# The last four experts of a decoder layer: weight units regrouped, and the work behind them done in column slices

## The chip, the cores and the metric

One core of a Trainium2 chip runs the kernel; its five engines (TensorE, here PE; VectorE, DVE; ScalarE, ACT; GpSimd, POOL; SyncE, SP) and sixteen DMA engines work side by side and meet on semaphores. The metric is the device time of one execution in microseconds (us), 605.56 us for the kernel before (median of three runs, 604.98 to 605.88).

## The reference, cut to what matters

All values are 32-bit floats. There are 256 tokens (two tiles of 128) of width 1024. The change concerns the end of the mixture of experts and the gated embedding behind it:

```python
x = x + hier_moe(rms_norm(x, g_ffn), ...)     # 4 groups x 8 experts, top-1 group, top-2 experts in it
x = x + (p @ w_ple) * sigmoid(rms_norm(x, g_ple) @ w_ple_gate)        # w_ple_gate: 1024 x 1024
out = rms_norm(x, g_final)
# inside hier_moe, for every expert:
a = h @ w_gate[e];  u = h @ w_up[e]           # 1024 -> 512
hid = silu(a) * u * gates[e]
y = y + hid @ w_down[e]                       # 512 -> 1024
```

## The kernel before, in words

The 32 experts are worked through in eight quads of four. Each expert has 32 slots for the tokens routed to it, so that the four experts of a quad fill the 128 partitions: expert e owns partitions 32e to 32e+31 of the accumulator, and a "strip" matmul (weights of 32 columns) serves one expert.

A quad takes 12 weight units of 2 MB: four of `w_gate`, four of `w_up`, four of `w_down`. They pass through a ring of eight slots (`ring`). SP issues every load, in order; before each it waits until PE has counted the slot as free (`ring_free`). A "whole" unit holds one expert's whole matrix, 16 KB in one piece for each partition. A unit "by part" holds a quarter of all four experts' matrices, four pieces of 4 KB for each partition. `comes_by_part` (L251) says which form a unit has: in the last quad the gate and up units are whole, the four down units come by part.

For a quad PE gathers the routed tokens (L1173, a matmul with the selection matrix), multiplies them with the gate units and then with the up units (L1192 for whole units, L1162 for units by part), turns the product (L1249), multiplies it with the down units into two banks of PSUM, and adds the result to the sum over all quads in banks 0 to 3 with a scatter matmul (L1274). ACT and DVE scale, multiply and copy between these steps. With whole units all four must have landed before the first product; a unit by part can be used as soon as it has landed. Between the parts of the last down PE runs 20 recorded filler matmuls (`stay_warm(5, 10)`, L1263).

After the last quad comes the tail. ACT and DVE copy the sum x out of the banks (L551, L867), PE turns x into 16 blocks (L922), ACT and DVE scale them into `gateT` (L427, L662), and PE multiplies `gateT` with `w_ple_gate` in five pieces (`PIECES`, L73; matmuls at L1309): token tile 0 in two pieces of 512 columns, token tile 1 in pieces of 512, 256 and 256. Each piece has all eight contraction chunks in a row. Behind a piece ACT takes the sigmoid (L563), DVE multiplies and adds (L881, L882), and ACT squares and sums for the last norm (L406). When a token tile is complete, ACT takes the root (L421), DVE inverts (L656) and scales (L898), and SP stores (L384). Token tile 0 is stored while PE works on tile 1. Each engine runs its instructions in the order of the code; the order is written out by hand.

## Time and profile before

| | us |
|---|---|
| three runs, median | 605.56 |
| the profiled execution's own time | 604.51 |
| its span, first to last instruction | 602.7 |
| PE busy in the span | 452.9 (75%) |
| ACT busy | 84.6 (14%) |
| DVE busy | 68.5 (11%) |

The span is what an argument from the profile works with; 1.81 us lie outside it. PE and the DMA engines take turns as the bound: the page's chain of work that ended last is PE for 53% and DMA for 39% of the span, and the DMA engines are at nine tenths or more of their time from about 135 us to 560 us, at 425 GB/s for the most part. After 565 us they have nothing left to load, and PE is at nine tenths to the end of its work.

### The profile page before, as it was taken

The numbers are of one execution on the slowest core, as the hardware profiler recorded it, in microseconds if no ns is written. First come the engines' busy times: TensorE is split into PE (matmuls) and PEld (weight loads), VectorE is DVE, ScalarE is ACT, GpSimd is POOL, SyncE is SP. The second block draws the span as 40 slices with busy tenths as digits, with TensorE's granted clock in tenths as the row PEclk, the third lists the DMA queues.
The fourth block names the chain that finished last, engine by engine and source line by source line (L and its number), as shares of the span: only waits on it lengthen the run. The fifth ranks groups of instructions, "written<-read, shape, count | busy, mean of one in ns | idle before, by whom it ended". The sixth has DMA issues, their size and how long they took to land.

```text
span 602.7 us, 6252 instructions
## 1 busy us (share of the span) xinstructions
PE 452.9 (75%) x2652; PEld 223.3 (37%) x2652; DVE 68.5 (11%) x195; ACT 84.6 (14%) x206; POOL 21.1 (3%) x39
## 2 busy tenths in 40 slices
PE   8999999998858664667557744875388439759995
PEld 8886555552322141214112411241124113314544
DVE  2002221440100000000000000000000000000233
ACT  5002133630010001000000000000000000000553
POOL 0107102000000000000000000000000000000000
PEclk9999999999987788868887878877788688779999
DMA  9996958559999999999999999999999999999401
GB/s 343 385 337 262 390 238 313 234 178 413 422 425 426 430 429 423 434 423 430 428 423 432 428 424 434 426 427 430 425 426 430 424 428 430 427 409 413 181 12 58
DMA packets 29209, 223.75 MB, mean 371 GB/s; under 512 B 4888, under 2 KB 5568, under 8 KB 18304
## 3 DMA queue, kind: packets, MB, share of 16 engines
q1 hardware_dynamic: 27616, 217.87, 87.0%
q0 software_dynamic: 1568, 5.52, 2.6%
q8 instruction: 19, 0.31, 0.2%
q14 instruction: 6, 0.05, 0.0%
HBM read 222.32 MB, written 1.06 MB: 371 GB/s over the span
## 4 chain that ended last, share of the span: by engine, by line
PE 53%; DMA 39%; issue 2%; DVE 2%; SPq 2%; ACT 2%; DVEq 0%; ACTq 0%
DMA ring<-in_w_down 17%; PE psum L1192 15%; DMA ring<-in_w_up 13%; DMA ring<-in_w_gate 9%; PE psum L951 7%; PE psum L1162 6%; PE psum L1309 5%; PE psum L995 4%; PE psum L1173 3%; PE psum L932 3%; PE psum L1274 2%; PE psum L955 2%; SPq L346 2%; PE psum L1094 1%; DVE qk_area L844 1%
## 5 line engine op out<-in xcount | busy, mean ns | idle before, releaser
L1192 PE MATMUL psum<-ring,bias_area 128*32 128x512 f32 x1216 | 172.3, 722 | 121.2 <-DMA ring<-in_w_up 51.7
L1192 PEld LDWEIGHTS psum<-ring,bias_area 128*32 128x32 f32 x1216 | 45.0, 128 | 222.0 <-issue 219.4
L951 PE MATMUL psum<-hT,ring 128*128 128x256 f32 x192 | 42.0, 380 | 0.9 <-ACT hT L427 0.9
L1173 PEld LDWEIGHTS psum<-pool_area,h_sb 128*128 128x128 f32 x256 | 34.5, 214 | 18.7 <-issue 18.7
L1173 PE MATMUL psum<-pool_area,h_sb 128*128 128x128 f32 x256 | 36.5, 302 | 3.8 <-issue 3.8
L951 PEld LDWEIGHTS psum<-hT,ring 128*128 128x128 f32 x192 | 36.3, 190 | 6.4 <-ACT hT L427 1.1
L1274 PE MATMUL psum<-qk_area,pool_area 128*128 128x512 f32 x64 | 29.4, 601 | 7.2 <-DVE qk_area L844 7.2
L1162 PE MATMUL psum<-ring,bias_area 128*32 128x512 f32 x272 | 31.8, 596 | 2.2 <-ACT bias_area L532 1.4
L995 PE MATMUL psum<-ring,hT 128*128 128x512 f32 x64 | 29.6, 598 | 0.0
L1309 PE MATMUL psum<-ring,bias_area 128*128 128x512 f32 (+1 forms) x80 | 27.7, 507 | 0.0
L427 ACT ACTIVATE bias_area<-psum,gains 128x128 f32<-128x128 f32 x40 | 11.4, 369 | 112.5 <-PE psum L1173 112.2
L932 PEld LDWEIGHTS psum<-hT 128*128 128x128 f32 x132 | 18.8, 220 | 15.3 <-issue 14.3
L932 PE MATMUL psum<-hT 128*128 128x128 f32 x132 | 22.3, 318 | 1.1 <-DVE hT L642 1.1
L842 DVE TENSOR_TENSOR bias_area<-attn_area,psum 128x512 f32<-128x512 f32 x8 | 5.5, 688 | 151.3 <-PE psum L1192 141.2
L535 ACT COPY qk_area<-psum 128x512 f32<-128x512 f32 x8 | 4.7, 586 | 124.5 <-PE psum L1192 102.4
L844 DVE COPY qk_area<-psum 128x512 f32<-128x512 f32 x8 | 5.5, 692 | 138.9 <-PE psum L1192 113.9
L1274 PEld LDWEIGHTS psum<-qk_area,pool_area 128*128 128x128 f32 x64 | 11.5, 189 | 25.7 <-issue 22.2
L532 ACT COPY bias_area<-psum 128x512 f32<-128x512 f32 x8 | 4.7, 586 | 115.9 <-PE psum L1249 115.9
L1309 PEld LDWEIGHTS psum<-ring,bias_area 128*128 128x128 f32 x80 | 15.1, 190 | 12.3 <-issue 11.5
L995 PEld LDWEIGHTS psum<-ring,hT 128*128 128x128 f32 x64 | 11.3, 190 | 11.0 <-issue 11.0
L1162 PEld LDWEIGHTS psum<-ring,bias_area 128*32 128x32 f32 x272 | 7.8, 109 | 18.6 <-issue 15.1
L955 PE MATMUL psum<-ring,hT 128*128 128x512 f32 x32 | 14.2, 595 | 0.0
(168 smaller groups left out, 273.2 us busy)
## 6 DMA issues: line engine op xcount, KB each, us to landing
ring<-in_w_down SPq DMA_DIRECT2D x32, 2048.0 KB, 18.8
ring<-in_w_gate SPq DMA_DIRECT2D x31, 2048.0 KB, 19.2
ring<-in_w_up SPq DMA_DIRECT2D x30, 2048.0 KB, 18.5
ring<-in_w_in SPq DMA_DIRECT2D x3, 2048.0 KB, 17.5
ring<-in_w_out SPq DMA_DIRECT2D x2, 2048.0 KB, 9.9
ring<-in_w_ple_gate SPq DMA_DIRECT2D x2, 2048.0 KB, 18.4
ring<-in_w_in SPq DMA_DIRECT2D x2, 1024.0 KB, 7.5
x_sb<-in_x SPq DMA_DIRECT2D x2, 512.0 KB, 3.8
```

Of the source, the lines that this page charges most:

```text
L346: sp.dma_start(unit(position % RING), w[bass.ds(quad0 + q, 1), part][0]).then_inc(arrived[position % RING], 16)
L427: last = act.activation(dest[:, c, :], psum[:, bank, P * c:P * c + P], ACT.Copy, scale=gains[:, which, first_chunk + c:first_chunk + c + 1])
L844: dve.tensor_copy(down_sb[:, 512:1024], psum[:, 7, :]).then_inc(s["down_vec"], 1)
L932: last = pe.matmul(psum[:, bank, 0:P], filler, filler, start=True, stop=True)
L951: return pe.matmul(psum[:, chunk_bank[m], half:half + SEQ], w[c // 2][:, c % 2, P * m:P * m + P], hT[:, c, :], start=(c == 0 and m % 2 == ...
L955: return pe.matmul(psum[:, 6 + t, :], hT[:, c, t * P:(t + 1) * P], w[c // 2][:, c % 2, 1024:1536], start=(c == 0), stop=(c == 7), skip_gro ...
L995: last = pe.matmul(psum[:, 2 * t + half, :], mixT[:, c, t * P:(t + 1) * P], w_c[:, 512 * half:512 * half + 512], start=first_one, stop=las ...
L1162: last = pe.matmul(psum[SLOTS * e:SLOTS * e + SLOTS, bank, :], lhsT[:, SLOTS * e:SLOTS * e + SLOTS], w_u[e][part], start=start, stop=stop, ...
L1173: last = pe.matmul(psum[:, 6 + half, P * (c % 4):P * (c % 4) + P], eighths(h_sb, t, c), select[:, t, :, :], start=(t == 0), stop=(t == 1))
L1192: last = pe.matmul(psum[SLOTS * e:SLOTS * e + SLOTS, bank, :], lhsT[:, SLOTS * e:SLOTS * e + SLOTS], slots[e][:, lo:lo + 512], start=start ...
L1274: last = pe.matmul(psum[:, 2 * t + half, :], scatterT[:, t * P:(t + 1) * P], down_sb[:, 512 * half:512 * half + 512], start=False, stop=False,
L1309: last = pe.matmul(psum[:, bank, 0:hi - lo], gateT[:, c, t * P:(t + 1) * P], w_g[c // 4][:, c % 4, lo:hi], start=(c == 0), stop=(c == 7))
```

## The change

It concerns the last quad and the tail only, and the rest of the program keeps its order.

- The last quad's up units come by part instead of whole.
- Its down units come as four column slices: slice s holds columns 256s to 256s+255 of all four experts' `w_down`, 16 pieces of 1 KB for each partition (2 MB).
- `w_ple_gate` comes as four slices of rows, 1 MB each with one piece of 8 KB for each partition. Slice s holds the rows that meet columns 256s to 256s+255 of x. SP issues down and gate slices in turn.
- The sum of the first seven quads is copied out of the banks before the last quad. The last quad's down is then done slice by slice: strips of 256 columns (`down_slice`), a copy by ACT, the scatter (`add_slice`), an addition into x by DVE, four transposes (`turn_slice`), two scalings by ACT.
- The product with `w_ple_gate` is done slice by slice too: for each s all five pieces get two of their eight chunks (`open_slice`), each piece in a bank of its own, and the down, add and turn of slice s+1 stand behind the first, second and third piece of slice s.
- The squares for the gate's norm are taken by slice, both token tiles' factors are computed at once, and the tail's tables and squares are in another order. The product of x with the last gain for a half of tile 1 moves from DVE to POOL.
- The fillers between the parts of the down are gone, and the gather of the last quad stands as one ahead of its gate product.

```diff
-PIECES = ((0, 0, 512, 0), (0, 512, 1024, 1), (1, 0, 512, 2), (1, 512, 768, 3), (1, 768, 1024, 0))
+PIECES = ((0, 0, 512, 0), (0, 512, 1024, 1), (1, 0, 512, 2), (1, 512, 768, 3), (1, 768, 1024, 7))
+SLICES, SLICE = 4, 256
+LAST_QUAD = [("gate", e) for e in range(QUAD)] + [("up", i) for i in range(4)]
+for piece in range(SLICES):
+    LAST_QUAD += [("down", piece), ("ple", piece)]
...
+        sliced_down = a["w_down"][0].rearrange("g (q e) (c p) (s n) -> (g q) s p (e c) n", e=QUAD, p=P, s=SLICES)
...
+            for kind, part in LAST_QUAD:
+                position = last_position(kind, part)
+                slot = position % RING
+                sp.wait_ge(ring_free, position + 1)
+                if kind == "gate":
+                    sp.dma_start(unit(slot), whole_gate[quad, part]).then_inc(slot_in[slot], 16)
+                elif kind == "up":
+                    sp.dma_start(expert_unit(slot), w_up[quad, part]).then_inc(slot_in[slot], 16)
+                elif kind == "down":
+                    sp.dma_start(unit(slot).rearrange("p (r n) -> p r n", n=SLICE), sliced_down[quad, part]
+                                 ).then_inc(slot_in[slot], 16)
+                else:
+                    sp.dma_start(unit(slot)[:, 0:2 * D], w_ple_gate[part]).then_inc(slot_in[slot], 16)
...
+            for s in range(SLICES):
+                act.wait_ge(slice_ps, s + 1)
+                act.copy(down_sb[:, SLICE * s:SLICE * s + SLICE], psum[:, 6, 0:SLICE]).then_inc(slice_act, 1)
+                act.wait_ge(turned_ps, 8 + s + 1)
+                for c in range(2):
+                    last = act.activation(gateT[:, 2 * s + c, :], psum[:, 5, SEQ * c:SEQ * c + SEQ], ACT.Copy,
+                                          scale=gains[:, 2, 2 * s + c:2 * s + c + 1])
+                last.then_inc(turned_act, 1)
...
+            open_piece(0)
+            for n in range(1, len(PIECES)):
+                open_piece(n)
+                if n == len(PIECES) - 1:
                     load_table(ACT.Sqrt)
+                square_piece(n - 1)
+            square_piece(len(PIECES) - 1)
+            for t in range(TILES):
+                root_of(3, t)
...
+            for t in range(TILES):
+                scale = invert(3, t)
+                for half in range(t, 2):
+                    dve.scalar_tensor_tensor(out=half_of(h_sb, t, half), in0=half_of(x_sb, t, half), scalar=scale,
+                                             in1=g_final[:, 512 * half:512 * half + 512], op0=ALU.mult,
+                                             op1=ALU.mult).then_inc(final_out, 1)
...
-                        if i and stage == "last":
-                            stay_warm(5, 10)
...
+            def down_slice(s):
+                rows = arrived_last("down", s).rearrange("p (e c n) -> p e c n", e=QUAD, c=4)
+                for c in range(4):
+                    for e in range(QUAD):
+                        last = pe.matmul(psum[SLOTS * e:SLOTS * e + SLOTS, 6, 0:SLICE],
+                                         hiddenT[:, c, SLOTS * e:SLOTS * e + SLOTS], rows[:, e, c, :],
+                                         start=(c == 0), stop=(c == 3), skip_group_check=True)
+                last.then_inc(slice_ps, 1)
+            def add_slice(s):
+                pe.wait_ge(slice_act, s + 1)
+                if s:
+                    pe.wait_ge(x_sliced, s)
+                for t in range(TILES):
+                    last = pe.matmul(psum[:, 4, SLICE * t:SLICE * t + SLICE], scatterT[:, t * P:(t + 1) * P],
+                                     down_sb[:, SLICE * s:SLICE * s + SLICE], start=True, stop=True)
+                last.then_inc(slice_added, 1)
+            def turn_slice(s):
+                pe.wait_ge(x_sliced, s + 1)
+                if s:
+                    pe.wait_ge(turned_act, 4 + s)
+                for c in range(2):
+                    for t in range(TILES):
+                        last = pe.transpose(psum[:, 5, SEQ * c + P * t:SEQ * c + P * t + P], pairs(x_sb, t, 2 * s + c),
+                                            ident)
+                last.then_inc(turned_ps, 1)
+            def open_slice(s, piece):
+                w_g = arrived_last("ple", s)
+                pe.wait_ge(turned_act, 4 + s + 1)
+                t, lo, hi, bank = PIECES[piece]
+                for c in range(2):
+                    last = pe.matmul(psum[:, bank, 0:hi - lo], gateT[:, 2 * s + c, t * P:(t + 1) * P],
+                                     w_g[:, D * c + lo:D * c + hi], start=(s + c == 0),
+                                     stop=(s == SLICES - 1 and c == 1), skip_group_check=True)
+                if s == SLICES - 1:
+                    last.then_inc(open_ps, 1)
+            down_slice(0)
+            add_slice(0)
+            turn_slice(0)
+            pe.wait_ge(copied_act, TILES)
+            for s in range(SLICES):
+                for piece in range(len(PIECES)):
+                    open_slice(s, piece)
+                    if s + 1 < SLICES and piece < 3:
+                        (down_slice, add_slice, turn_slice)[piece](s + 1)
```

On PE, the program before has after the last parts of the down (`ring,bias_area`, 32 columns of weights) the scatter, the turning of x and then each piece's eight chunks in a row:

```order
L1162 MATMUL psum<-ring,bias_area 32x512 x7
L932 MATMUL psum<-hT 128x128 x10
L1162 MATMUL psum<-ring,bias_area 32x512 [waits slot_in2]
L1162 MATMUL psum<-ring,bias_area 32x512 x7
L1274 MATMUL psum<-qk_area,pool_area 128x512 [waits m_down_vec,m_down_act]
L1274 MATMUL psum<-qk_area,pool_area 128x512 x3
L922 MATMUL psum<-consts,x_sb 128x128 [waits summed]
L922 MATMUL psum<-consts,x_sb 128x128 x3
...
L1309 MATMUL psum<-ring,bias_area 128x512 [waits slot_in3,turned_vec]
L1309 MATMUL psum<-ring,bias_area 128x512 x3
L1309 MATMUL psum<-ring,bias_area 128x512 [waits slot_in4,turned_act]
L1309 MATMUL psum<-ring,bias_area 128x512 x3
```

Eight of its twelve rows are the end of the last quad; the product stands behind all of them. The program after has at the same place, from the first slice of the down on (L1406 down, L1417 scatter, L1428 turning, L1438 product with `w_ple_gate`):

```order
L1406 MATMUL psum<-ring,bias_area 32x256 [waits slot_in7,m_hidT_sb]
L1406 MATMUL psum<-ring,bias_area 32x256 x15
L1417 MATMUL psum<-qk_area,pool_area 128x256 [waits slice_act]
L1417 MATMUL psum<-qk_area,pool_area 128x256
L1428 MATMUL psum<-consts,x_sb 128x128 [waits x_sliced]
L1428 MATMUL psum<-consts,x_sb 128x128 x3
L1438 MATMUL psum<-ring,bias_area 128x512 [waits turned_act,slot_in0,copied_act]
L1438 MATMUL psum<-ring,bias_area 128x512
L1406 MATMUL psum<-ring,bias_area 32x256 [waits slot_in1]
L1406 MATMUL psum<-ring,bias_area 32x256 x15
L1438 MATMUL psum<-ring,bias_area 128x512 [waits turned_act,slot_in0]
L1438 MATMUL psum<-ring,bias_area 128x512
```

The product with `w_ple_gate` has moved ahead of three of the four down slices, and the rows repeat in this pattern for the later slices.

On SP, the last loads before, after the whole gate units:

```order
L346 DMA ring<-in_w_gate 128x4096 [waits ring_free] x4
L346 DMA ring<-in_w_up 128x4096 [waits ring_free] x4
L342 DMA ring<-in_w_down 128x4x1024 [waits ring_free] x4
L378 DMA ring<-in_w_ple_gate 128x2x2048 [waits ring_free] x2
L384 DMA out_x<-h_sb 128x512 [waits final_out] x2
```

And after (L397 up, L399 down slice, L402 gate slice, the last row a store of the result):

```order
L395 DMA ring<-in_w_gate 128x4096 [waits ring_free] x4
L397 DMA ring<-in_w_up 128x4x1024 [waits ring_free] x4
L399 DMA ring<-in_w_down 128x16x256 [waits ring_free]
L402 DMA ring<-in_w_ple_gate 128x2048 [waits ring_free]
L399 DMA ring<-in_w_down 128x16x256 [waits ring_free]
L402 DMA ring<-in_w_ple_gate 128x2048 [waits ring_free]
...
L407 DMA out_x<-h_sb 128x512 [waits final_out] x2
```

Four parts and two units of gate weights have become eight loads in turn, with pieces of 1 KB in the down slices.

On ACT, the end of the program before (L563 sigmoid, L406 square, L421 root, L397 a table load):

```order
L563 ACTIVATE h_sb<-psum,rstd 128x512 [waits inverted,gate_logits_ps]
L406 ACTIVATE attn_area,sum_sq<-x_sb 128x512 [waits squared,final_x]
L563 ACTIVATE h_sb<-psum,rstd 128x256 [waits inverted,gate_logits_ps]
L406 ACTIVATE attn_area,sum_sq<-x_sb 128x256 [waits squared,final_x]
L563 ACTIVATE h_sb<-psum,rstd 128x256 [waits inverted,gate_logits_ps]
L397 ACT_TABLE_LOAD
L397 ACTIVATE warm<-eps 128x1
L406 ACTIVATE attn_area,sum_sq<-x_sb 128x256 [waits squared,final_x]
L421 ACTIVATE root<-sum_sq,base 128x1 [waits based,squared]
L574 ACTIVATE h_sb<-h_sb,rstd 128x512 [waits inverted,gained]
```

And after (L604 sigmoid, L429 square, L444 root, L420 a table load, L623 the scaling of half of tile 1):

```order
L604 ACTIVATE h_sb<-psum,rstd 128x512 [waits inverted,gate_logits_ps]
L429 ACTIVATE attn_area,sum_sq<-x_sb 128x512 [waits squared,final_x]
L604 ACTIVATE h_sb<-psum,rstd 128x256 [waits inverted,gate_logits_ps]
L429 ACTIVATE attn_area,sum_sq<-x_sb 128x512 [waits squared,final_x]
L604 ACTIVATE h_sb<-psum,rstd 128x256 [waits inverted,gate_logits_ps]
L420 ACT_TABLE_LOAD
L420 ACTIVATE warm<-eps 128x1
L429 ACTIVATE attn_area,sum_sq<-x_sb 128x256 [waits squared,final_x] x2
L444 ACTIVATE root<-sum_sq,base 128x1 [waits based,squared] x2
L623 ACTIVATE h_sb<-h_sb,rstd 128x512 [waits inverted,gained]
```

The squares stand one piece later than before, and both roots stand at the very end behind one table load. Before, tile 0's root stood behind its second piece.

## Rows read from the trace of the kernel before

**Rows 1.** Chain of waits, its end: start us, us, what.

```profile
509.63 26.12 DMA ring<-in_w_up
...
535.89 8.79 PE psum L1192 x64
...
562.61 3.67 PE psum L1274 x8
566.28 2.01 PE psum L922 x16
568.30 27.52 PE psum L1309 x80
```

**Rows 2.** Timeline of the last quad: start, us, engine, operation, [idle before].

```profile
516.30 3.64 PE L1192 MATMUL psum<-ring,bias_area 128*32 128x512 f32 x16 [3.66 <-DMA ring<-in_w_gate]
...
545.52 0.74 PE L1249 MATMUL psum<-consts,bias_area 128*128 128x128 f32 x4 [0.46 <-DVE bias_area L842]
546.30 0.59 ACT L532 COPY bias_area<-psum 128x512 f32<-128x512 f32 x1 [16.53 <-PE psum L1249]
...
546.94 1.93 PE L1162 MATMUL psum<-ring,bias_area 128*32 128x512 f32 x16 [0.68 <-ACT bias_area L532]
...
548.79 2.50 PE L932 MATMUL psum<-hT 128*128 128x128 f32 x20
```

**Rows 3.** Windows: busy by engine, granted clock (PEclk), DMA share, GB/s.

```profile
512.00:515.40 3.40, 0.64 (x6) 0.45 (x5) 1.02 (x2) 0.00 (x0) 0.00 (x0) 1.00 1.02 434
515.40:522.20 6.80, 5.90 (x27) 3.01 (x28) 0.00 (x0) 0.00 (x0) 0.00 (x0) 0.50 1.00 426
...
532.50:539.30 6.80, 3.41 (x17) 0.92 (x21) 0.00 (x0) 0.00 (x0) 0.00 (x0) 0.50 0.99 401
```

**Rows 4.** Windows with loads of small, 16 KB and 4 KB pieces.

```profile
28.00:32.00 4.00, 4.00 (x20) 3.54 (x19) 0.00 (x0) 0.00 (x0) 0.00 (x0) 1.00 1.03 305
500.00:508.00 8.00, 7.10 (x54) 2.16 (x47) 1.02 (x2) 0.59 (x1) 0.00 (x0) 0.89 1.02 430
537.00:545.00 8.00, 8.00 (x62) 2.24 (x54) 0.23 (x1) 0.00 (x0) 0.00 (x0) 0.86 1.02 407
```

**Rows 5.** DMA from 26 to 28 us: packets of all queues.

```profile
DMA packets 1325, 0.52 MB, mean 259 GB/s; under 512 B 794, under 2 KB 1280, under 8 KB 1322
```

**Rows 6.** SP's last loads: ns min/median/max of an issue.

```profile
L346 SPq DMA_DIRECT2D ring<-in_w_up x4: 328/430/431, 508.3 to 509.6; - x4
L342 SPq DMA_DIRECT2D ring<-in_w_down x4: 385/506/5801, 529.6 to 531.1; - x4
```

**Rows 7.** Timeline of the tail, ACT and DVE.

```profile
567.27 2.21 ACT L427 ACTIVATE bias_area<-psum,gains 128x128 f32<-128x128 f32 x8 [0.36 <-PE psum L922]
...
577.48 0.63 ACT L406 ACTIVATE attn_area<-x_sb 128x512 f32<-128x512 f32 x1 [1.58 <-DVE x_sb L882]
...
585.52 1.41 DVE L898 SCALAR_TENSOR_TENSOR h_sb<-x_sb,rstd,g_final_sb 128x512 f32<-128x512 f32 x2
...
588.94 0.69 ACT L563 ACTIVATE h_sb<-psum,rstd 128x512 f32<-128x512 f32 x1 [2.13 <-PE psum L1309]
589.66 0.69 DVE L881 TENSOR_TENSOR h_sb<-h_sb,hT 128x512 f32<-128x512 f32 x1 [2.72 <-ACT h_sb L563]
...
595.85 0.47 ACT L563 ACTIVATE h_sb<-psum,rstd 128x256 f32<-128x256 f32 x1 [1.52 <-PE psum L1309]
596.34 1.28 ACT L397 ACT_TABLE_LOAD   x1
...
597.74 0.40 ACT L406 ACTIVATE attn_area<-x_sb 128x256 f32<-128x256 f32 x1
...
598.26 0.29 ACT L421 ACTIVATE root<-sum_sq,base 128x1 f32<-128x1 f32 x1
598.59 0.16 DVE L656 RECIPROCAL rstd<-root 128x1 f32<-128x1 f32 x1 [1.36 <-ACT root L421]
...
598.85 0.72 ACT L574 ACTIVATE h_sb<-h_sb,rstd 128x512 f32<-128x512 f32 x1 [0.29 <-DVE rstd L656]
```

222 lines of the change are left out of this document (129 added, 93 removed).

## The prediction

> **What bounds the kernel now.** I read the page's strips first (PE and DMA, in 40 slices), then the end of the chain of waits, then the timeline of the last quad and of the tail, and last the windows and SP's queue for the loads. The reader is to see three stretches. Up to 535.9 us the chain is a load: `ring<-in_w_up` for 26.12 us, and the up product cannot begin until all four units are there [rows 1]. From 535.89 to 595.82 us the chain is PE nearly without a gap: the up product 8.79, the down, the scatter 3.67, the turning of x 2.01, the product with `w_ple_gate` 27.52 [rows 1]. From there to 602.7 us it is a chain of small work on ACT and DVE and the last stores, 6.9 us. So the span is the landing of the last up unit, plus PE's work behind it, plus the short tail. In the down PE does not wait for data: behind its parts stand 20 filler records of 2.43 us (548.79 to 551.22; 2.50 in the row, its end modelled), three times over, 7.3 us in all [rows 1, 2]. The product with `w_ple_gate` is 46% of PE's time in that stretch, and it can start only when all of x is turned.
>
> **Part 1, the loads up to the last up part.** The gate units are issued and landed as before: PE gets them at 516.30 [rows 2]. The second half of the gather and the routing weights now come ahead, in the 3.66 us in which PE waits for them. The gate product then ends near 524 to 527 and is on no path, since up data come later. Four up units whole took 19.6 us behind the gate units (516.3 to 535.9). By part they are pieces of 4 KB instead of 16 KB, and the engines, with a share of 1.02 in both windows, move 407 GB/s with these and 430 with those [rows 4]. 19.6 x 430/407 = 20.7: the last part lands at 537.0, 1.1 us later than the whole units. But behind it stands a quarter of the product (16 records, 1.93 us [rows 2]) instead of 8.79 us. The turned product is ready after DVE 0.7, PE 0.74, ACT 0.59 and three hand-overs: 541.5, or 543.5 if the clock is low for it.
>
> **Part 2, when the first down slice is there.** Its pieces are 1 KB, and no load of the trace before consists of such pieces alone. From the two windows: a DMA engine takes 4096/(407/16) = 161 ns for 4 KB in a 4 KB piece and 152 ns in a 16 KB piece, so a piece costs 11.5 ns on top of 37.4 ns for each KB, and 1 KB takes 49 ns: 335 GB/s, 6.3 us for a slice of 2.1 MB. The bounds: 430 GB/s if the piece's size is nothing (4.9 us), and 305 GB/s, the window from 28 to 32 us, full of small packets (6.9 us) [rows 4]. I take 6.3, since it comes from the same queue and the same kind of transfer. That the queue can supply 2048 pieces in 6.3 us (325 in a microsecond) is not shown for such a transfer; from 26 to 28 us 1325 packets passed in 2 us [rows 5], so I cost it at nothing, and keep the other end for a rival. Slice 0 lands at 537.0 + 6.3 = 543.3, and with a gate slice of 1 MB (8 KB pieces, 2.5 us) the next pairs follow every 8.8 us: down 1 at 552.1, down 2 at 560.9, down 3 at 569.7, the last gate slice at 572.2. SP issues these loads as slots come free; an issue that finds the queue full holds SP (one of the four of the down took 5.8 us against 0.4 [rows 6]), but only later loads stand behind it, and the stores come 20 us later.
>
> The Trainium skill (DMA: Bandwidth & Descriptors, Why small descriptors are slow) puts the cost of a small piece at a fixed 3 cycles for each packet beside one cycle for 32 bytes. By that 1 KB would cost 35 cycles against 131 for 4 KB, that is 381 GB/s here and 5.5 us for a slice, an estimate. The two windows speak for a cost of a piece twice to three times as high. The forecast would move by 0.8 us.
>
> **Part 3, the first slice's chain.** Nothing covers it. Down: 32 records of 256 columns, as many columns as 16 of 512: 1.85 us (546.94 to 548.79 [rows 2]). ACT's copy of 256 columns: 0.45, beside 0.59 for 512 [rows 2]. Scatter: 4 records of 256, a quarter of the 3.67 us for 8 of 512 [rows 1]: 0.92. DVE's addition 0.7. Four transposes at 2.01/16 [rows 1]: 0.5. ACT's two scalings 0.45 each. Five hand-overs at about 0.13. Sum 6.0: the product with `w_ple_gate` begins at 549.3 instead of 568.3.
>
> **Part 4, PE from there on.** The product has the same matmuls, 27.5 us [rows 1]. Between its pieces stand three more slices: 3 x (1.85 + 0.92 + 0.5) = 9.8, and 0.9 for the changes between strips and full matmuls. The waits within (copy, addition, scaling) are each covered by a piece of 1.7 us. Only down 1 comes late: wanted at 549.3 + 1.7 = 551.0, landed at 552.1, 1.1. Down 2 is wanted at 562.6 and is there at 560.9. PE would end at 549.3 + 27.5 + 9.8 + 0.9 + 1.1 = 588.6.
>
> **Part 5, the clock.** Until now the fillers left PE no gap in the down. The granted clock fell to 0.50 at 515.4, after PE had stood idle since 512.6, stayed there until 522.2 with PE working from 516.3 on, and fell again in the window from 532.5 to 539.3 [rows 3]. In the new order PE works 1.9 us of each 5.1 between up parts, then has four short gaps in the first slice. If the clock is low from the last up part on, the first chain costs 1.85 + 0.92 + 0.5 = 3.3 more (2.9 behind the landing of slice 0, as the end of the turning is hidden) and some 3 us of the product run at half speed, 1.5: 4.4 less the 1.1 of down 1, 3.3. If it is full, nothing. I take half, 1.6: PE ends at 590.2, 5.6 us earlier than 595.8.
>
> The Trainium skill (TensorE: Matmul & The Clock Gate, HAM oscillation — how this bites in real kernels) says that bursts of matmuls shorter than the wait for data behind them start cold each time, and this is a rule against the change. The fall at 515.4 and at 532.5 agrees with it. By it alone the 3.3 us are paid in full and the span is 602.3. It is a rival below.
>
> **Part 6, the tail.** Before, the last piece left ACT 0.03 us behind PE; from the last end of PE to the end of the span it was 6.9 us. Now: all pieces end within 5.1 us of PE's end. ACT's sigmoids (0.69) wait for both factors, a table load (1.28) and each other; DVE needs 2 x 0.69 and a hand-over a piece [rows 7]. With E for PE's end: DVE has x of piece 2 at E + 0.6. ACT squares it (0.72) before it takes the last sigmoid (0.47): E + 1.9. Table load and its first use 1.5: E + 3.35. Two squares of 0.5: E + 4.35. Two roots of 0.33: E + 5.0. DVE inverts the first (0.2), scales two halves (1.41), inverts the second (0.2) and scales the last half (0.75): from E + 4.7 to E + 7.3 [rows 7]. From the end of the last scaling to the end of the span it was 602.7 - 599.57 = 3.1. Sum 10.4 instead of 6.9: the tail gives 3.5 back, because token tile 0, stored 10 us before the end until now, is scaled behind everything. POOL's product is needed only at E + 6.5.
>
> **The sum.** 590.2 + 10.4 = 600.6 of span, 2.1 less than 602.7. The profiled execution took 604.51 with 1.81 outside its span, so 602.4; the median of the three runs is 1.05 above it: 603.5 us.
>
> **Rivals.**
> - The clock is full all the way. For it: the gaps of the first slice are about 1 us each, and from 539.3 to the down the gaps of 0.5 and 0.7 us did not lower it [rows 2, 3]. Span 588.6 + 10.4 = 599.0, time 601.9.
> - The clock is low from the last up part until the product runs. For it: rows 3 as read above. Against it: PE's work is stretched by the low clock, so that its gaps shrink. PE ends at 591.9, span 602.3, time 605.2, no change.
> - Slower: the 1 KB slices are the bound. For it: nothing here shows a long run of such pieces, and the issue of 5.8 us [rows 6] shows a queue that fills. The cadence of PE is 27.5/4 + 3.3 + 0.3 = 10.5 a slice; 8.0 of it for 2.1 MB (262 GB/s) is where loads start to be felt, and about 9.6 us a slice (218 GB/s) is where the gain is gone. At 180 GB/s a pair takes 11.7 + 2.5 = 14.2, the last lands at 537.0 + 56.8 = 593.8, PE ends 6.9 later at 600.7, span 611.1, time 614.0. Against it: 305 GB/s in a window that has mostly smaller packets.
> - The interleaving stalls PE: each switch to a down, scatter or turn waits 0.5 us more than I cost it, nine times, 4.5 us. Then 603.5 + 4.5 = 608.0. Against it: each has 1.7 us of cover.
>
> **How the numbers follow.** Forecast as summed 0.35; full clock 0.21; low clock 0.20; slices bound by loads 0.15; stalls 0.09. The forecast's own range is 602.2 to 605. Under 0.2% (1.2 us) this kernel's measurement can't tell from no change, so faster means below 604.3: nearly all of the forecast and all of the full clock, 0.53. Within: a little of the forecast and most of the low clock, 0.20. Slower: the rest, 0.27. The range reaches from the full clock with slices at 4.9 us (another 1.1 less and some margin: 600) over the stalls to a mild form of the load bound (about 230 GB/s and a late start), 609.
>
> **What would show it.** Right: the last up part lands within 1 us of 537.0; down slices land some 8.8 us apart; PE has no wait for `in_w_down` over 1.5 us after the first; the product with `w_ple_gate` starts near 549 to 552 and PE ends at 588 to 592; from there 10 to 11 us to the end. Wrong: down slices more than 11 us apart, PE idle between the pieces, a granted clock of half in the product beyond its first 4 us, or a tail of under 8 or over 12 us.

## The result and the profile after

The kernel after takes 599.75 us (median of four runs, 598.75 to 600.60) beside 605.72 us of the kernel before on the same chip (604.98 to 607.03): a ratio of 0.990, 95% interval 0.9879 to 0.9921, some 6 us faster. Run again in a later set it gave 600.28 us beside 605.20 (0.9908, 0.9888 to 0.9928). The forecast was 603.5 us with 600.0 as its low end. The sign was right; the gain was more than twice the forecast, and the first median lies just outside the range. The profiled execution of after took 598.75 us with a span of 596.9, against 604.51 and 602.7.

The page of after, first its busy times and then the strips of PE, of its granted clock and of the DMA engines over the span in 40 slices:

```profile
PE 443.2 (74%) x2664; PEld 216.2 (36%) x2664; DVE 68.8 (12%) x193; ACT 83.6 (14%) x212; POOL 22.4 (4%) x40
...
PE   8999999999867566656575646674676566957993
...
PEclk9999999999998688867877888688877986999998
DMA  8997968659999999999999999999999999999901
GB/s 340 394 325 281 388 246 298 232 179 410 424 422 430 426 429 427 425 431 426 429 427 426 430 426 430 427 428 430 426 430 423 426 429 426 412 395 373 364 31 70
```

The reader is to see the four slices of 15 us at 412 to 364 GB/s, from 507 to 567 us: there the pieces of 4 KB and 1 KB pass, and the DMA engines stay at nine tenths of their time or more. PE's busy time fell by 9.7 us, of which 7.3 are the fillers.

The end of the chain of waits of after (start us, us, what), which answers to [rows 1]:

```profile
509.49 21.75 DMA ring<-in_w_up
...
532.34 4.02 SPq L402
...
536.40 14.47 DMA ring<-in_w_down
...
550.92 1.93 PE psum L1406 x32
552.85 1.91 PE psum L1438 x4
...
578.34 6.89 PE psum L1438 x20
...
585.26 0.70 ACT h_sb L604
```

In the kernel before the loads left the chain at 535.89, and 60 us of PE followed. Now a load is on it until 550.87 (down slice 1), and 34.3 us of PE follow. The rest of that gap was work that now stands beside the loads. The row of SP (L402) is the end of its issue of gate slice 0, which lasted from 524.00 to 536.37; slice 1 could be issued only behind it, but the DMA engines were busy all that time (share 1.02 to 1.05 from 524 to 536.4), so they lost no time by it.

The timeline of PE in the last quad (start us, us, engine, line, operation, [idle before <- who ended it]), which answers to [rows 2]:

```profile
531.28 1.92 PE L1389 MATMUL psum<-ring,bias_area 128*32 128x512 f32 x16 [3.21 <-DMA ring<-in_w_up]
536.40 3.54 PE L1389 MATMUL psum<-ring,bias_area 128*32 128x512 f32 x16 [3.20 <-DMA ring<-in_w_up]
...
540.80 0.66 PE L1397 MATMUL psum<-consts,bias_area 128*128 128x128 f32 x4 [0.41 <-DVE bias_area L936]
542.51 1.93 PE L1406 MATMUL psum<-ring,bias_area 128*32 128x256 f32 x32 [1.05 <-DMA ring<-in_w_down]
...
548.70 1.96 PE L1438 MATMUL psum<-ring,bias_area 128*128 128x512 f32 x4 [1.02 <-ACT bias_area L587]
550.92 1.93 PE L1406 MATMUL psum<-ring,bias_area 128*32 128x256 f32 x32 [0.26 <-DMA ring<-in_w_down]
...
578.18 8.77 PE L1438 MATMUL psum<-ring,bias_area 128*128 128x256 f32 x28
```

L1389 is an up part, L1397 the turning, L1406 a down slice, L1438 the product with `w_ple_gate`. The product begins at 548.70, before at 568.30 [rows 1]. Between it and the end PE has one wait, 0.26 us, and ends at 578.18 + 8.77 = 586.95, against 595.8. The row of 3.54 us, beside 1.92 for the same sixteen matmuls, is the low clock. In this execution it fell on the last up part, and the work it delayed waited for down slice 0 anyway. The same stretches as windows (us, length, busy of PE, PEld, DVE, ACT, POOL, granted clock, DMA share, GB/s), beside [rows 3, 4]:

```profile
536.40:540.00 3.60, 3.60 (x17) 0.72 (x17) 0.00 (x0) 0.00 (x0) 0.00 (x0) 0.53 1.10 364
542.40:544.50 2.10, 1.93 (x32) 1.13 (x32) 0.00 (x0) 1.19 (x2) 0.00 (x0) 1.00 1.03 356
548.00:551.00 3.00, 2.04 (x8) 0.76 (x12) 0.00 (x0) 1.46 (x6) 0.00 (x0) 1.00 1.07 392
```

The tail, ACT, DVE and POOL in after's timeline, which answers to [rows 7]:

```profile
588.53 1.28 ACT L420 ACT_TABLE_LOAD   x1
...
590.93 0.47 ACT L444 ACTIVATE root<-sum_sq,base 128x1 f32<-128x1 f32 x2
...
593.03 0.72 ACT L623 ACTIVATE h_sb<-h_sb,rstd 128x512 f32<-128x512 f32 x1 [1.63 <-DVE rstd L709]
...
587.83 1.37 DVE L955 TENSOR_TENSOR x_sb<-x_sb,h_sb 128x256 f32<-128x256 f32 x1
...
589.56 0.42 DVE L955 TENSOR_TENSOR x_sb<-x_sb,h_sb 128x256 f32<-128x256 f32 x1
...
587.55 1.36 POOL L682 TENSOR_TENSOR h_sb<-x_sb,g_final_sb 128x512 f32<-128x512 f32 x1 [425.69 <-DVE x_sb L955]
```

From PE's end to the span's end it is 596.9 - 586.95 = 9.95 us, where it had been 6.9: here the change gives back 3 us of the 8.9 by which PE ends earlier.

### The profile page after: what moved, and what is told of

The parts are those of the page before. It is cut to its first block, busy times and chain, and to the rows that moved or that the text cites. A ratio compares the mean times of both kernels' runs of the same rounds, so it can differ in the third digit from the quotient of the medians.

```text
span 596.9 us, 6305 instructions
## 1 busy us (share of the span) xinstructions
PE 443.2 (74%) x2664; PEld 216.2 (36%) x2664; DVE 68.8 (12%) x193; ACT 83.6 (14%) x212; POOL 22.4 (4%) x40
## 3 DMA queue, kind: packets, MB, share of 16 engines
HBM read 222.32 MB, written 1.06 MB: 374 GB/s over the span
## 4 chain that ended last, share of the span: by engine, by line
PE 48%; DMA 42%; DVE 2%; SPq 2%; issue 2%; ACT 2%; DVEq 0%; ACTq 0%
DMA ring<-in_w_down 20%; PE psum L1259 14%; DMA ring<-in_w_up 12%; DMA ring<-in_w_gate 9%; PE psum L1018 7%; PE psum L1239 5%; PE psum L1062 4%; PE psum L1438 4%; PE psum L1212 3%; PE psum L1022 2%; PE psum L1339 2%; SPq L360 1%; PE psum L1161 1%; PE psum L1406 1%; DMA x_sb<-in_x 1%
## 5 line engine op out<-in xcount | busy, mean ns | idle before, releaser
L1259 PE MATMUL psum<-ring,bias_area 128*32 128x512 f32 x1088 | 155.8, 729 | 111.4 <-DMA ring<-in_w_down 50.5
L1259 PEld LDWEIGHTS psum<-ring,bias_area 128*32 128x32 f32 x1088 | 40.5, 129 | 202.9 <-issue 200.5
L1212 PEld LDWEIGHTS psum<-pool_area,h_sb 128*128 128x128 f32 x256 | 32.6, 205 | 18.0 <-issue 18.0
L1212 PE MATMUL psum<-pool_area,h_sb 128*128 128x128 f32 x256 | 34.5, 292 | 3.8 <-issue 3.8
L1339 PE MATMUL psum<-qk_area,pool_area 128*128 128x512 f32 x56 | 25.7, 601 | 6.3 <-DVE qk_area L897 6.3
L1438 PE MATMUL psum<-ring,bias_area 128*128 128x512 f32 (+1 forms) x80 | 29.5, 512 | 1.0 <-ACT bias_area L587 1.0
L1062 PE MATMUL psum<-ring,hT 128*128 128x512 f32 x64 | 29.6, 598 | 0.0
L1239 PE MATMUL psum<-ring,bias_area 128*32 128x512 f32 x208 | 24.1, 595 | 1.5 <-DVE bias_area L715 0.9
L450 ACT ACTIVATE bias_area<-psum,gains 128x128 f32<-128x128 f32 x32 | 9.2, 368 | 102.1 <-PE psum L1212 102.1
L1438 PEld LDWEIGHTS psum<-ring,bias_area 128*128 128x128 f32 x80 | 14.7, 190 | 10.5 <-issue 9.6
L999 PEld LDWEIGHTS psum<-hT 128*128 128x128 f32 x72 | 10.6, 218 | 13.6 <-issue 12.6
L1389 PE MATMUL psum<-ring,bias_area 128*32 128x512 f32 x64 | 9.3, 707 | 7.2 <-DMA ring<-in_w_up 7.2
L999 PE MATMUL psum<-hT 128*128 128x128 f32 x72 | 13.5, 325 | 1.1 <-DVE hT L695 1.1
```

The lines of the kernel that those rows point to most:

```text
L450: last = act.activation(dest[:, c, :], psum[:, bank, P * c:P * c + P], ACT.Copy, scale=gains[:, which, first_chunk + c:first_chunk + c + 1])
L999: last = pe.matmul(psum[:, bank, 0:P], filler, filler, start=True, stop=True)
L1062: last = pe.matmul(psum[:, 2 * t + half, :], mixT[:, c, t * P:(t + 1) * P], w_c[:, 512 * half:512 * half + 512], start=first_one, stop=las ...
L1212: last = pe.matmul(psum[:, 6 + half, P * (c % 4):P * (c % 4) + P], eighths(h_sb, t, c), select[:, t, :, :], start=(t == 0), stop=(t == 1))
L1239: last = pe.matmul(psum[SLOTS * e:SLOTS * e + SLOTS, bank, :], lhsT[:, SLOTS * e:SLOTS * e + SLOTS], w_u[e][part], start=start, stop=stop, ...
L1259: last = pe.matmul(psum[SLOTS * e:SLOTS * e + SLOTS, bank, :], lhsT[:, SLOTS * e:SLOTS * e + SLOTS], slots[e][:, lo:lo + 512], start=start ...
```

## The experiments

Three things were open: what each part of the change is worth, which term of the sum was mis-sized, and whether the 3 us of the tail can be had back. Twelve kernels were run in three sets, each set on a chip of its own and with its own runs of before, so ratios are compared across sets and times only within one.

### What the parts are worth

**Before, without its fillers.** PE runs 7.3 us of fillers in the down of before. Is the gain only that they went?

```diff
-                        if i and stage == "last":
-                            stay_warm(5, 10)
```

> The kernel before with one edit: the fillers between the parts of the last down (3 x 20 records, 7.3 us) are gone. Theory 'early product' (the changed kernel gains because the product with w_ple_gate begins when a quarter of x is there, and PE stays full behind it): only 2 to 4 us are gained here. PE then waits for the down parts instead, the last of which lands near 556, the product begins near 565 instead of 568.3, span 599 to 601, and a fall of the clock in the waits may take 1 to 2 us of it back. Theory 'fillers' (the changed kernel's 5.8 us are the fillers it dropped): 5.5 to 7.3 us less, span 595.5 to 597.

Measured: 602.22 us beside 604.99 (0.9947, 0.9930 to 0.9964), span 600.8. PE in its down:

```profile
546.82 3.64 PE L1162 MATMUL psum<-ring,bias_area 128*32 128x512 f32 x32 [0.68 <-ACT bias_area L532]
551.25 1.92 PE L1162 MATMUL psum<-ring,bias_area 128*32 128x512 f32 x16 [0.79 <-DMA ring<-in_w_down]
556.35 3.43 PE L1162 MATMUL psum<-ring,bias_area 128*32 128x512 f32 x16 [3.17 <-DMA ring<-in_w_down]
...
566.21 27.67 PE L1307 MATMUL psum<-ring,bias_area 128*128 128x512 f32 x80
```

In place of the 7.3 us of fillers PE now waits 0.79 + 3.17 for loads and pays 1.5 for a low clock (3.43 instead of 1.92); the product begins 1.9 us earlier (566.21 against 568.13 in the same view of before). So taking the fillers out of before gives 2.8 us in the median, about half of what the change gives and within the 2 to 4 that the theory of the early product allowed. The waits for loads under them were not in the prediction, which called the down of before free of them because none showed. The other half needs the new order of loads and work; the shares need not add up, as the next two kernels show.

**After, with the product behind all four slices.**

```diff
-            for s in range(SLICES):
-                for piece in range(len(PIECES)):
-                    open_slice(s, piece)
-                    if s + 1 < SLICES and piece < 3:
-                        (down_slice, add_slice, turn_slice)[piece](s + 1)
+            for s in range(1, SLICES):
+                down_slice(s)
+                add_slice(s)
+                turn_slice(s)
+            for piece in range(len(PIECES)):
+                for s in range(SLICES):
+                    open_slice(s, piece)
```

> The kernel after with one edit in PE's order: down, scatter and turning of all four slices come first, then the product piece by piece with all eight chunks in a row, as before. Loads and slices are those of the kernel after. Theory 'early product': PE waits for down slice 3, which lands near 567.5, the first-slice chain of 6 us stands behind it uncovered, the product begins at 573 to 575 and ends at 601 to 603; the pieces end 7 us apart again, so the tail may be 1 to 2 us shorter than 9.9: span 609 to 613. Theory 'fillers': the product's place does not matter, span 596 to 599.

Measured: 611.64 us (1.0118, 1.0095 to 1.0141), span 610.2. PE waits for each slice, and the product begins at 573.6, 25 us later than in after (the second row ends at 600 us, the edge of its window):

```profile
568.67 1.93 PE L1406 MATMUL psum<-ring,bias_area 128*32 128x256 f32 x32 [1.92 <-DMA ring<-in_w_down]
...
573.58 26.59 PE L1438 MATMUL psum<-ring,bias_area 128*128 128x512 f32 x75
```

Slices without the interleaving are a loss of 7 us against before. With it they gain 5 to 6: the interleaving carries the change. The loads kept their order here, so three gate slices (2.5 us each by the forecast's rule, an estimate) still went ahead of the last down slice. How much of the 7 us is that order, and not the slices, was not run.

**After, with whole up units.** The load by part goes back to one expert a unit, and PE waits for all four and frees their slots together:

```diff
-                    sp.dma_start(expert_unit(slot), w_up[quad, part]).then_inc(slot_in[slot], 16)
+                    sp.dma_start(unit(slot), whole_up[quad, part]).then_inc(slot_in[slot], 16)
...
-                rows = arrived_last("up", i).rearrange("p (e c f) -> p e c f", e=QUAD, c=2)
+            ups = [arrived_last("up", e) for e in range(QUAD)]
...
```

> The kernel after with the last quad's up units whole again, as before (four units of 16 KB pieces, all four needed for the first matmul). Theory 'early product' with the up parts as a term of their own: the up product runs from 535.9 for 8.8 us (first half of it at the low clock) instead of ending at 539.9, the first down slice begins near 546.8 instead of 542.5, the product near 553, less the 0.3 us that PE waited for down slice 1: span about 601, 4 us more than the kernel after. Rival 'the first down slice is the gate': the parts buy nothing beyond 1 us, span 597 to 598.

Measured: 604.76 us beside 604.99 (0.9987, 0.9970 to 1.0004), span 603.8: no gain left. The up product runs as one block behind its data, with half the clock at its start, and the first piece of the product with `w_ple_gate` is slow too:

```profile
536.82 9.07 PE L1387 MATMUL psum<-ring,bias_area 128*32 128x512 f32 x64 [12.09 <-DMA ring<-in_w_up]
...
554.30 3.52 PE L1435 MATMUL psum<-ring,bias_area 128*128 128x512 f32 x4 [1.02 <-ACT bias_area L587]
```

The median is of ten runs from 602.34 to 607.05. In the profiled execution, one above the median, the product begins 5.6 us later than in after (554.30 against 548.70), and 1.6 more go to the low clock (3.52 instead of 1.96). It reaches the end but for 0.3, as PE waits for no slice behind the first. The low clock is a part of the 5.6 too: the 64 up matmuls took 9.07 us, where the 64 gate matmuls of the same shape took 7.07 in the same trace, 2.0 less. The expectation had a span of about 601 and 603.8 came: the product began 1.3 us later than the 553 expected, and its first piece cost the 1.6. In the median the up parts are therefore worth as much as the whole gain, though only together with the slices; that these two are not additive is what the two runs show. How much of their worth is the shorter block behind the last landing, and how much the clock, one profile does not part. The remaining parts of the change (the sum copied out early, the gather in one, the squares by slice) were not run apart.

### The price of small pieces

In the next three kernels the down slices' bytes are laid out for the size of the piece, so the down weights are other numbers than the reference's; the amounts and the work are the same. In the first a slice is one piece of 16 KB for each partition:

```diff
-                    sp.dma_start(unit(slot).rearrange("p (r n) -> p r n", n=SLICE), sliced_down[quad, part]
-                                 ).then_inc(slot_in[slot], 16)
+                    sp.dma_start(unit(slot), whole_down[quad, part]).then_inc(slot_in[slot], 16)
```

> The kernel after with each down slice loaded as one contiguous piece of 16 KB per partition instead of 16 pieces of 1 KB (the same bytes of other weights, so the output is not the reference's). My cost of a piece (11.5 ns) gives a slice of 4.9 instead of 6.3 us of load; the first slice then lands before the hidden values are turned (542.1), so PE gains 0.3 to 0.4 there and the 0.3 us wait for slice 1: span 596.2 to 596.5, and the landings of two down slices stand 7.4 us apart instead of 8.4 to 8.8. Rival 'small pieces are a large cost hidden elsewhere': 2 us or more faster.

Measured: 600.05 us (0.9914, 0.9894 to 0.9934), span 598.8: no better than after. Over its first slices the DMA engines move 428 GB/s (381 and 371 in the same two windows of after), but these windows also show what became of it:

```profile
540.00:544.00 4.00, 3.18 (x18) 1.62 (x18) 0.69 (x1) 1.33 (x2) 0.00 (x0) 0.50 1.01 428
544.00:551.00 7.00, 4.60 (x37) 2.29 (x29) 0.69 (x1) 2.14 (x6) 0.00 (x0) 0.84 1.01 428
```

Slice 0 is there early, PE is still turning the hidden block, and the granted clock is 0.50: its down takes 3.39 us and the product begins at 550.96. Only the first slice and down 1 wait for a load in after, 1.05 and 0.26 us. Of the first, 0.67 would stay as a wait for ACT's copy, as it does here. So faster loads could win some 0.6 us, an estimate from these rows, and the low clock took more than that.

With pieces of 512 B (r = 32), then of 256 B (r = 64):

```diff
-                    sp.dma_start(unit(slot).rearrange("p (r n) -> p r n", n=SLICE), sliced_down[quad, part]
+                    pieces = a["w_down"][0].rearrange("g (q e) f n -> (g q) (e f n)", e=QUAD)[quad].rearrange(
+                        "(p r s n) -> s p r n", p=P, r=32, s=SLICES)
...
+                        sp.dma_start(unit(slot).rearrange("p (r n) -> p r n", r=32), pieces[part]
```

> The kernel after with its down slices loaded in 4096 pieces of 512 B instead of 2048 of 1 KB (as many bytes of other weights, so the output is not the reference's). By 37.4 ns for each KB and 11.5 for a piece a slice takes 7.7 us, the landings of two down slices stand 10.2 us apart, which is PE's own cadence of 10.3: the first slice comes 1.3 later, slice 1 makes PE wait some 2.5 us, then nothing: span 600 to 602. Rival 'pieces are free while the queue is full': span as the kernel after.

Measured: 602.79 us beside 605.20 (0.9957, 0.9942 to 0.9971), span 600.6: half of the gain is gone. The span is as expected, the way to it is not. In its profile the first slice begins at 543.51, 1.0 us later than in after, and runs low (3.05 us), as does the first piece of the product (3.62 us). PE waits for no later slice: the 2.5 us expected for slice 1 fell under these two. PE ends 3.7 us later than in after, and some 2.8 of it are the low clock in this one execution, so what the pieces themselves cost is not told apart.

> The same with 8192 pieces of 256 B (output not the reference's). By my cost of a piece a slice takes 10.7 us, a pair 13.2; the loads then set the cadence, the last gate slice lands near 589 and PE ends 7 us later: span 605 to 607. This is the rival 'slices bound by the loads' made to happen: PE waits for in_w_down in every slice. If the queue cannot supply pieces that fast it is more, over 612. Rival 'PE stays the bound': under 602.

Measured: 610.94 us (1.0086, 1.0062 to 1.0110), span 609.4. The DMA engines from 540 to 548 us in after, in the kernel with 512 B and in that with 256 B:

```profile
DMA packets 2096, 2.95 MB, mean 368 GB/s; under 512 B 32, under 2 KB 1980, under 8 KB 1980
q1 hardware_dynamic: 2096, 2.95, 107.2%
```

```profile
DMA packets 3090, 2.55 MB, mean 319 GB/s; under 512 B 28, under 2 KB 2962, under 8 KB 2962
q1 hardware_dynamic: 3090, 2.55, 106.0%
```

```profile
DMA packets 3256, 1.72 MB, mean 215 GB/s; under 512 B 3144, under 2 KB 3144, under 8 KB 3144
```

The last number of a queue's row is the time of its packets as a share of 16 engines. In after that is 8 us x 16 x 1.072 = 137.2 us of packets. The 116 that are not small are 8 KB pieces of a gate slice; by the forecast's rule (37.4 ns a KB and 11.5 a piece) 0.311 us each, 36.1 us. The rest, 101.1 us over 1980 packets, is 51 ns for 1 KB, an estimate in that it takes the 8 KB pieces by the rule; the forecast had 49. In the kernel with 512 B it is in the same way (135.7 - 128 x 0.311) / 2962 = 32 ns, by the rule 30. With 256 B the mean rate is 215 GB/s, and PE has to wait for the loads to the end:

```profile
556.41 12.99 SPq L405
569.45 14.44 DMA ring<-in_w_down
583.93 1.93 PE psum L1409 x32
```

This is the rival "the slices are the bound", made true. The span is 2.4 to 4.4 us longer than expected (609.4 for 605 to 607), and it shows an error in the rival's own sum: it counted 6.9 us of PE behind the last landing, for the last gate slice. What counts is down slice 3, and in after PE works 586.95 - 571.45 = 15.5 us from its start to the end. With that and the tail of 10, 583.93 + 15.5 + 10 + 1.8 = 611.2 us, the time of that execution (611.21; the median is 610.94). The gain is gone once down 3 starts after 604.5 - 1.8 - 10 - 15.5 = 577.2; from 537.0 on, with three gate slices of 2.5 between, that is 8.2 us a slice, some 256 GB/s, an estimate, where the prediction had 218.

### The clock

**After, unchanged, in the second set.**

> The kernel after, unchanged, once more. In its first profile the granted clock was full in the first down slice and PE ended at 587.0; with the 16 KB pieces it was half there, the slice took 3.44 instead of 1.93 us, and PE ended near 589. Theory 'the clock is a toss': the executions of this one kernel spread over 1.5 to 2.5 us, median 599.5 to 600.5, and the profile may show either. Rival 'the difference was the 16 KB load': always 596.5 to 597.2 of span and a spread under 1 us.

Measured: 600.28 us (598.97 to 600.64), span 598.2. The same program, and the low stretch lies elsewhere. It falls on the third up part and on the first down slice:

```profile
531.53 3.23 PE L1389 MATMUL psum<-ring,bias_area 128*32 128x512 f32 x16 [3.20 <-DMA ring<-in_w_up]
536.67 1.92 PE L1389 MATMUL psum<-ring,bias_area 128*32 128x512 f32 x16 [1.92 <-DMA ring<-in_w_up]
...
542.74 3.35 PE L1406 MATMUL psum<-ring,bias_area 128*32 128x256 f32 x32 [2.60 <-DMA ring<-in_w_down]
...
550.35 1.96 PE L1438 MATMUL psum<-ring,bias_area 128*128 128x512 f32 x4 [1.02 <-ACT bias_area L587]
```

The product begins 1.65 us later than in the first profile (550.35 against 548.70): 1.42 of it is the first slice at the low clock, 0.23 a later landing. The span is 1.3 longer, as the 0.26 for down 1 falls away. So the profile of one execution says only where the clock fell in that one.

**Fillers ahead of the last two up parts (12) and behind the turning (6).**

```diff
             for i in range(4):
+                if i > 1:
+                    stay_warm(7, 12)
                 rows = arrived_last("up", i).rearrange("p (e c f) -> p e c f", e=QUAD, c=2)
...
+            stay_warm(7, 6)
             pe.wait_ge(main_s["hidT_sb"], n + 1)
```

> The kernel after with filler matmuls where PE waits in the last quad: 12 before the third and 12 before the fourth up part (2.7 us each in gaps of 3.2), 6 behind the turning of the hidden values (1.4 us). Theory 'the clock is a toss': the clock stays full, the last up part takes 1.93 and the first slice 1.93 in every execution, the span is 596.5 to 597 and the median lies 0.5 to 1.5 us under that of the kernel after. Rival 'the landing of the first slice hides the clock': no change of the median.

Measured: 599.77 us (598.76 to 602.67; 0.9911, 0.9885 to 0.9937), span 598.5: no change that can be told. The expectation of a full clock and a span of at most 597 missed. The clock stayed full to the first slice and fell behind it:

```profile
542.76 1.93 PE L1409 MATMUL psum<-ring,bias_area 128*32 128x256 f32 x32 [1.27 <-DMA ring<-in_w_down]
...
548.95 3.65 PE L1441 MATMUL psum<-ring,bias_area 128*128 128x512 f32 x4 [1.02 <-ACT bias_area L587]
```

PE's gaps between these two rows are 0.48, 0.88 and 1.02 us, so gaps of about 1 us are enough; the prediction had named them as a reason for a full clock. Whether the fillers moved the low stretch there or chance did, one profile does not say.

**Fillers also behind the first slice's down (2), addition (4) and turning (4).**

```diff
             down_slice(0)
+            stay_warm(7, 2)
             add_slice(0)
+            stay_warm(7, 4)
             turn_slice(0)
+            stay_warm(7, 4)
```

> The kernel after with filler matmuls (512 columns each, into the spare PSUM bank) in every gap that TensorE has between the third up part and the first piece of the product: 12 ahead of each of the last two up parts, 6 behind the turning of the last hidden block, 2 behind the first down slice, 4 behind its addition and 4 behind its turning. Theory 'the clock falls where TensorE waits, and falls somewhere as long as any of these gaps is left': now no matmul group from the third up part to the first product piece is seen at half clock (the up parts 1.92, the first slice 1.9 to 2.0, the product's first piece 1.9 to 2.0), span 596.5 to 597.0, the median 0.5 to 1.5 us under that of the kernel after (598.7 to 599.5 beside its 600.0), and its runs lie closer together. Rival 'the clock costs the median nothing, since the low stretch falls on work that waits for loads anyway': same median within 0.3 us. Rival 'fillers get in the way': they delay the first slice or its turning, median 0.5 to 1 us above.

Measured: 598.96 us (598.80 to 601.38) beside 605.17 (0.9905, 0.9891 to 0.9919), span 597.3. In this profile every group is at full speed:

```profile
536.90 1.92 PE L1391 MATMUL psum<-ring,bias_area 128*32 128x512 f32 x16 [0.33 <-DMA ring<-in_w_up]
...
542.94 1.93 PE L1409 MATMUL psum<-ring,bias_area 128*32 128x256 f32 x32 [1.24 <-DMA ring<-in_w_down]
...
549.13 1.95 PE L1441 MATMUL psum<-ring,bias_area 128*128 128x512 f32 x4
```

Five of its six runs lie within 0.4 us, from 598.80 to 599.16; the sixth took 601.38. But its ratio is that of after, which has runs of 598.75 and 598.97 without it: the intervals overlap. The span of 597.3, above the 597.0 expected at most, comes from a first slice that landed 0.43 us later than in after. By the medians as ratios (0.9897 here, 0.9901 and 0.9919 in the two sets of after) the fillers bring something between nothing and 1.3 us; by the ratios with their intervals (0.9905 beside 0.9900 and 0.9908) nothing. A gain is not shown.

### The tail

**After, with its tail in another order.** ACT squares piece 2 and loads the root's table ahead of the last squares and takes tile 0's root alone; DVE scales tile 0 beside ACT's last squares; the product of x with the last gain goes from POOL to DVE.

```diff
...
+            open_piece(3)
+            open_piece(4)
+            square_piece(2)
+            load_table(ACT.Sqrt)
+            root_of(3, 0)
+            for n in range(3, 5):
+                square_piece(n)
+            root_of(3, 1)
...
-            pool.tensor_tensor(half_of(h_sb, 1, 0), half_of(x_sb, 1, 0), g_final[:, 0:512], ALU.mult).then_inc(gained, 1)
...
+            dve.tensor_tensor(half_of(h_sb, 1, 0), half_of(x_sb, 1, 0), g_final[:, 0:512], ALU.mult).then_inc(gained, 1)
+            invert(3, 0)
+            scaled_out(0, 0)
```

> The kernel after with only its tail in another order: ScalarE squares piece 2 and loads the root table ahead of the last pieces' squares, takes tile 0's root at once and tile 1's behind the last squares; VectorE scales tile 0 beside ScalarE's last squares; the product of tile 1's first half with the gain goes from GpSimd to VectorE. Theory 'the tail of 9.95 us is a chain over ScalarE, and what is moved off it comes off the time': the last scaling ends about 5.5 us behind TensorE's last piece instead of 6.8, time 1.0 to 1.5 us under that of the kernel after. Rival 'the stores set the end': they are issued earlier but the last one's landing moves by less than 0.4 us. Rival 'VectorE becomes late instead': the last scaling of tile 1 is behind four others there, no gain or 0.5 us worse.

Measured: 598.41 us (597.80 to 599.21; 0.9885, 0.9871 to 0.9899), span 597.4. In the profiled execution, one with a low clock, PE ends at 588.44, and from there it is 8.96 us instead of 9.95. The end of its chain:

```profile
591.16 0.19 ACT root L444
...
592.66 0.66 DVE h_sb L961
...
593.49 0.72 ACT h_sb L626
```

The last scaling ends at 594.21, 5.8 us behind PE, where in after it was 593.75 - 586.95 = 6.8. So 1 us of the 3 that the tail gave back comes off again, as the theory had it; the expected 5.5 us was 0.3 short.

**Both, the fillers of the last clock kernel and this tail.**

> Both edits of a_warm2 and a_tail together. If the two stretches are independent (the one ends where TensorE begins the product, the other begins where it ends), their gains add: 1.5 to 2.5 us under the kernel after, 597.5 to 598.5 us. If each moves the end by less than a few tenths, it is within 0.5 us of the kernel after.

Measured: 597.84 us (597.77 to 598.71; 0.9883, 0.9869 to 0.9898), span 596.1: the fastest of the study, 1.1 us under the fillers alone (598.96), PE's end at 587.14 and again 8.96 behind it. Beside the tail alone (598.41, four runs each) the difference is within the scatter.

**Only the product of x back from POOL to DVE.**

```diff
-            pool.tensor_tensor(half_of(h_sb, 1, 0), half_of(x_sb, 1, 0), g_final[:, 0:512], ALU.mult).then_inc(gained, 1)
...
+            dve.tensor_tensor(half_of(h_sb, 1, 0), half_of(x_sb, 1, 0), g_final[:, 0:512], ALU.mult).then_inc(gained, 1)
```

> The kernel after with one edit: the product of tile 1's first half with the gain, which GpSimd makes in 1.36 us while VectorE adds the last piece in 1.37 us (the same addition takes 0.42 us for the pieces before), is made by VectorE behind that addition. Theory 'the two engines hold each other up, but ScalarE's chain of sigmoid, table load, squares and roots decides': the addition falls to 0.42 us, and the time stays within 0.3 us of the kernel after. Rival 'the addition is on the path, ScalarE's squares wait for it': 0.7 to 0.9 us faster. Rival 'VectorE's addition takes 1.37 us for another reason': it stays at 1.3 to 1.4 us.

Measured: 599.40 us (598.90 to 601.15; 0.9910, 0.9896 to 0.9925). The addition is short again, and nothing comes of it:

```profile
588.50 0.42 DVE L952 TENSOR_TENSOR x_sb<-x_sb,h_sb 128x256 f32<-128x256 f32 x1
```

PE's end to the span's end is 597.6 - 587.62 = 9.98 us, as in after. ACT's table load starts 1.6 us behind PE's end in both (588.53 - 586.95 and 589.21 - 587.62), so the long addition was on no path.

## Why the forecast missed

The mechanism held: the product began when a quarter of x was there, and its pieces hid the later slices. What failed is the size of four small terms of the sum, and they all fell on the same side. Forecast and the two profiles of after, at the points that the prediction named:

| | forecast | after | off | after, second set | off |
|---|---|---|---|---|---|
| last up part at PE | 537.0 | 536.40 | -0.6 | 536.67 | -0.3 |
| first down slice begins (Part 2) | 543.3 | 542.51 | -0.8 | 542.74 | -0.56 |
| first slice's chain without a low clock (Part 3) | 6.0 | 6.2 | +0.2 | 6.19 | +0.19 |
| product's start to PE's end (Part 4) | 39.3 | 38.25 | -1.05 | 37.93 | -1.37 |
| clock (Part 5) | +1.6 | 0 | -1.6 | +1.42 | -0.18 |
| tail (Part 6) | 10.4 | 9.95 | -0.45 | 9.92 | -0.48 |
| span (off: the last five rows added) | 600.6 | 596.9 | -3.7 | 598.2 | -2.4 |

The first profile is of the fastest of its four runs (598.75; the others took 599.23 to 600.60). So the steps that failed are these: the pace of the loads, with the wait for down 1 that it puts into Part 4, and the tail, in both profiles, about 2 us; and the clock in the first alone, 1.6 us, the largest single term there.

- **Part 5, the clock.** It put half of 3.3 us on the path. In the first profile the low clock fell on the last up part and cost nothing; in the second it cost 1.42 us in the first slice. That the second comes so near to 1.6 is luck, for the 1.6 was half of a sum and no event that was expected. The rival "the clock is full" came closest to the first with a span of 599.0, and the rival "low until the product runs" (602.3) was in neither. The kernel with all gaps filled puts the price of the clock between nothing and 1.3 us in the median, below the 1.6 taken and far from 3.3.

  The Trainium skill (TensorE: Matmul & The Clock Gate, HAM oscillation — how this bites in real kernels) has bursts that are shorter than the wait for data behind them start cold each time; its own case has bursts of about 2 us and waits of 3 to 5. Here the third and the fourth up part followed such a wait of 3.2 us in the first profile, and only the fourth ran low (3.54 us instead of 1.92); in the second the third did (3.23 us), and the fourth, behind a wait of 1.92, did not. So not every such burst started low in these traces, and a rule taken as certain would have overstated the price.
- **Parts 1 and 2 and the wait in Part 4.** The price of a piece was right: 49 ns forecast, 51 worked out from the trace. What was off is the pace of the pairs. Down 1 followed slice 0 after 550.92 - 542.51 = 8.4 us where 8.8 stood, slice 0 came 6.1 us behind the last up part instead of 6.3, and that part was itself 0.6 early. The share of 1.07 fits this: packets overlap a little on a DMA engine, and a rate worked out at a share of one is too low by that (128 pieces x 51 ns / 1.07 = 6.1 us). So down 1 was late by 0.26 us and not by 1.1. The three later slices took 9.55 us (3 x (1.86 + 0.86 + 0.46)) for 9.8; the 0.9 for the changes of shape held.

  The estimate that the prediction worked out by the Trainium skill (DMA: Bandwidth & Descriptors, Why small descriptors are slow (HBM only)) was 5.5 us for a slice, and with 2.5 for a gate slice pairs every 8.0 us. The measured 8.4 lies midway between this and the forecast. The prediction called its own cost of a piece two to three times that one; by its figures it is three times (11.5 ns beside 3 x 161/131 = 3.7).
- **Part 6** had the tail in the right order and 0.45 us too long; the chain went over ACT's table load and squares as written, and POOL's product was not on it. The 3 us that it takes back are real.
- **The baseline.** The prediction's opening paragraph said that PE does not wait for data in the down of before. That was true of the trace and misleading: without its fillers PE waited 4 us there. The fillers covered loads for the most part, and 1.9 of their 7.3 us delayed the product; taking them out gave half as much as the change. The sum was not hurt by this, since it was built anew from the landings.
- **The range.** All four terms had been set toward the slow side: half of the low clock, the slower rate, a late down 1, a long tail. Its bounds, put together, would have been 603.5 less 1.6 for the clock, 1.1 for down 1 and 1.4 for the first slice at 430 GB/s: 599.4. It left out the last of these and stopped at 600.0. The second set's 600.28 would have lain within it, so the edge itself teaches little; that the forecast had less than half of the gain does.
- Rivals that fell: the slices as the bound (the interleaved product hid them; pieces of 512 B cost half of the gain, and it took 256 B to lose all of it), and stalls at the switches (one wait, of 0.26 us).

## What to carry to other kernels

When a chain is "landing, then a block of work", cut both the load and the work to the same slices and put the next slice's small steps between pieces of the long product: the cut without the interleaving was a loss of 7 us here (with the loads still in turn), the interleaving without the cut of the loads ahead of it no gain. Before filling a gap or counting fillers as cover, run the kernel once without them, since they may themselves be the path. And when a forecast is a sum of small terms of unknown size, check which way each was rounded before setting the near end of the range.

## What the runs showed of the hardware

- A DVE addition of two SBUF operands took 1.37 us beside a GpSimd multiplication of 1.36 us that had started 0.28 us earlier, and 0.42 us without it. It ended 0.29 us behind GpSimd's. The Trainium skill (SBUF — State Buffer, SBUF: two separate sides) has the two engines hold one pair of ports exclusively for a whole instruction when both inputs of DVE lie in SBUF and GpSimd reads SBUF too; the trace agrees in that DVE waited out GpSimd's, at a cost of 0.95 us that was off the path.
- One packet of 1 KB took 51 ns of a DMA engine and one of 512 B 32 ns, estimates from the share of 1.07 and 1.06. From 540 to 548 us the load rate was 368 GB/s with 1 KB pieces, 319 with 512 B and 215 with 256 B.
- One issue held SP for up to 12.4 us in after and for up to 18.4 with 256 B pieces, and for at most 1.2 us with 16 KB pieces in the same order of loads. So it goes with the number of pieces waiting. Only later loads stood behind it.
- The granted clock fell at different places in two executions of the same program, though the gaps up to the fall were the same (0.7 and 3.2 us between up parts). It also fell where PE had no gap above 1.02 us since the first slice, in the kernel with 24 + 6 fillers, and in the kernel with whole up units, where PE had been busy from 536.82 to 545.9 and at full clock from 541 on. What decides between them stays open.
